# First weight piece multiplied with x as it arrives, norm applied to its outputs; constants and tile 2 loaded later

## The diff under test

Piece 0 is asked for at once, without waiting for x; pieces 1 to 3 are asked for behind the last part of tile 1's x. For both tiles, piece 0 is multiplied with x scaled by the gain alone (`ts`) as each slab arrives, beside the squares, and 1/rms is multiplied onto the two outputs; then the normed tile is written over the scaled one. The tiles alternate from piece 0 on. Products of zeros (`idle`) stand ahead of the two first products and of piece 1. The constants `c32` and the row constants are loaded three slots in, `ones` comes from a memset, and x of tile 2 is loaded in four parts, at slots 22, 25, 28 and 31, where it was one load at slot 21.

```diff
--- before.py
+++ after.py
@@ -547,11 +547,19 @@
         def f1_first():
 
             norm = Norm(0, 0, GM)
-            lag = [(0, 0), (0, 1), (0, 2), (1, 0), (1, 1)]
-            for j in range(3, NFC):
-                lag += [(0, j), (1, j - 1)]
-            lag.append((1, NFC - 1))
-            slots = [lambda h=h, j=j: up(P_GU1, j, j, xnM if h else xnF, G if h else HIDA, h == 1) for h, j in lag]
+            lag = [(0, 0), (1, 0)]
+            for j in range(1, NFC):
+                lag += [(0, j), (1, j)]
+
+            def piece(h, j):
+                if j == 0:
+                    idle(16 if h else 20)
+                    first_piece(h, xnM if h else xnF)
+                else:
+                    if (h, j) == (0, 1):
+                        idle(8)
+                    up(P_GU1, j, j, xnM if h else xnF, G if h else HIDA, h == 1)
+            slots = [lambda h=h, j=j: piece(h, j) for h, j in lag]
             lag = [(0, 0), (0, 1)]
             for j in range(2, KC):
                 lag += [(0, j), (1, j - 2)]
@@ -1017,30 +1025,32 @@
             dst = xT[:, i % 3, :, :]
             dma("sp", ch_x[i % 3], dst.rearrange("p k t -> p (k t)"), x_d[i], writes=[dst])
 
+        def load_part(i, q):
+            dst = xT[:, i % 3, 2 * q:2 * q + 2, :]
+            dma("sp", P.dma_chan(f"x{i}{q}"), dst.rearrange("p k t -> p (k t)"), x_d[i][:, 2 * q * T:(2 * q + 2) * T], writes=[dst])
+
         ubf = ub[:, :, :].rearrange("p n t -> p (n t)")
         wutv = xT[:, 2, :, :].rearrange("p k t -> p (k t)")
-        for nm, dst, src in (
-            ("c32", c32[:, :], cst_d),
-            ("pv", pv[:, :], pv_d),
-        ):
-            dma("act", P.dma_chan("su_" + nm), dst, src, writes=[dst])
+        dma("act", P.dma_chan("su_pv"), pv[:, :], pv_d, writes=[pv[:, :]])
+        memset(accb[:, :, :], 0.0)
+        memset(onesb, 1.0)
+        FR.load()
         for h in range(2):
             for q in range(4):
                 dst = xT[:, h, 2 * q:2 * q + 2, :]
                 dma("sp", P.dma_chan(f"x{h}{q}"), dst.rearrange("p k t -> p (k t)"), x_d[h][:, 2 * q * T:(2 * q + 2) * T],
                     reads=[xT[:, 0, 6:8, :]] if h else [], writes=[dst])
-            if h == 0:
-                FR.load([xT[:, 0, 0:2, :]])
         for _ in range(NF - 1):
-            FR.load([xT[:, 0, 6:8, :]])
+            FR.load([xT[:, 1, 6:8, :]])
         for nm, dst, src in (
+            ("c32", c32[:, :], cst_d),
             ("bif", bif[:, :], rowp_d[:, 0:8].partition_broadcast(128)),
             ("wif", ubf[:, 1024:1088], wif_d),
             ("bv", ubf[:, 1088:1600], rowp_d[:, 8:520].partition_broadcast(128)),
             ("wpl", ubf[:, 0:512], wpl_d),
             ("psc", ubf[:, 512:1024], rowp_d[:, 520:1032].partition_broadcast(128)),
         ):
-            dma("sp", P.dma_chan("su_" + nm), dst, src, reads=[xT[:, 0, 6:8, :]], writes=[dst])
+            later.setdefault(3, []).append(lambda nm=nm, dst=dst, src=src: dma("sp", P.dma_chan("su_" + nm), dst, src, writes=[dst]))
         memset(mhalf[:, :], -0.5, eng="pool")
         memset(Cf[:, :, :], 0.0, eng="pool")
         memset(zh[:, :, :], 0.0, eng="pool")
@@ -1048,18 +1058,40 @@
         memset(mp[:, :, :, :], 0.0, eng="pool")
         memset(vaug[:, :, :, :], 0.0, eng="pool")
         memset(vaug[:, :, :, 128:129], 1.0, eng="pool")
-        cp(cbf[:, :], c32[:, 0:384])
-        for h, dst in enumerate((xnF, xnM)):
-            first = Norm(h, h, G1)
-            steps = [first.square_pe] * KC + [lambda k=k, f=first, d=dst: f.apply(k, d) for k in range(KC)]
-            if h == 0:
-                for fn in steps:
-                    fn()
-            else:
-                for n, fn in enumerate(steps):
-                    defer(1 + n // 8, fn)
+        def idle(n):
+
+            b = mbank()
+            for _ in range(n):
+                mm(PS(b), accb[:, 0, 0:128], accb[:, 0, :], True, True)
+
+        def first_piece(h, dst):
+
+            norm = Norm(h, h, G1)
+            w = FR.at(0, P_GU1)
+            bb = (fbank(), fbank())
+            s = mbank()
+            for k in range(KC):
+                x = norm.x(k)
+                ts(dst[:, k, :], x, pcol(G1 + k), ALU.mult)
+                q = sqt[:, turn("sq", 3), :]
+                act(q, x, AF.Square)
+                for n, b in enumerate(bb):
+                    c = k * 256 + n * 128
+                    mm(PS(b), w[:, c:c + 128], dst[:, k, :], k == 0, k == KC - 1)
+                mm(PS(s), onesb, q, k == 0, k == KC - 1)
+            if h:
+                FR.release(0)
+            norm.rsqrt(s)
+            r0, r1 = turn("tmp", 3), turn("tmp", 3)
+            tt(TMPF(r0), PS(bb[0]), rs[:, h, :], ALU.mult)
+            act(TMPF(r0), TMPF(r0), AF.Silu)
+            tt(TMPF(r1), PS(bb[1]), rs[:, h, :], ALU.mult)
+            tt((G if h else HIDA)(0), TMPF(r0), TMPF(r1), ALU.mult)
+            for k in range(KC):
+                norm.apply(k, dst)
 
         def setup():
+            cp(cbf[:, 0:256], c32[:, 0:256])
             cp(wif[:, :], ubf[:, 1024:1088])
             cp(bv[:, :], ubf[:, 1088:1600])
             ts(pvh[:, 0:20], pv[:, BO:BO + 20], 0.5, ALU.mult)
@@ -1134,11 +1166,12 @@
                     low += 1
             assert low <= m0 + 30, low - m0
             begin.setdefault(m0, []).append((i, ready))
-        defer(6, setup)
+        defer(8, setup)
         for k in range(KC):
-            defer(12 + k, lambda k=k: fold(k))
-        defer(12 + KC, fold_out)
-        defer(13 + KC, lambda: load_x(2))
+            defer(14 + k, lambda k=k: fold(k))
+        defer(14 + KC, fold_out)
+        for q in range(4):
+            defer(22 + 3 * q, lambda q=q: load_part(2, q))
         prep_f1(2, 34, 1, 11)
         for n in range(NM):
             defer(50 + 3 * n, MR.load)
```

## The computation

```python
def rms_norm(x, g):
    xf = x.astype(jnp.float32)
    y = xf * lax.rsqrt(jnp.mean(xf * xf, axis=-1, keepdims=True) + NORM_EPS)
    return (y * g.astype(jnp.float32)).astype(x.dtype)

def swiglu_ffn(x, w_gu, w_down):                     # hidden width D_FF = 2816
    gate, up = jnp.split(x @ w_gu, 2, axis=-1)
    return (jax.nn.silu(gate) * up) @ w_down

for l in range(DEPTH):                               # DEPTH = 1
    x = x + 0.5 * swiglu_ffn(rms_norm(x, ffn1_norm_g[l]), ffn1_w_gu[l], ffn1_w_down[l])
    x = x + hybrid_mixer(rms_norm(x, mix_norm_g[l]), w_in[l], ...)   # mLSTM and pooling, gated, projected
    x = x + 0.5 * swiglu_ffn(rms_norm(x, ffn2_norm_g[l]), ffn2_w_gu[l], ffn2_w_down[l])
return rms_norm(x, final_norm_g)
```

## The kernel as it stood

| quantity | value |
|---|---|
| median of the three timed runs | 5502.42 us |
| lowest and highest of them | 5389.68, 5818.41 us |
| the profiled execution, its own time | 5367.98 us |
| its span (slowest core; all cores) | 5366.1 us (5349.7 to 5366.1) |
| mean granted TensorE clock, per core | 0.994 to 0.995 |
| TensorE matmul busy | 5231.2 us, 97% |
| VectorE, ScalarE, GpSimd busy | 42%, 28%, 25% |
| chain that ended last, by engine | PE 92%, DMA 3%, POOL 2% |

### Its profile

The page is one execution under the profiler, slowest core; times in us unless marked ns, Lnnn a source line. Parts: engine busy times, 40 slices in busy tenths (PEclk is TensorE's granted clock), DMA queues, the critical chain, the costliest instruction groups (busy, mean ns, idle before and its releaser), DMA issues.

```text
span 5366.1 us, 78454 instructions; the slowest of 8 cores (5349.7 to 5366.1 us)
## 1 busy us (share of the span) xinstructions
PE 5231.2 (97%) x25347; PEld 2434.8 (45%) x25854; DVE 2239.0 (42%) x3581; ACT 1520.4 (28%) x2779; POOL 1324.3 (25%) x1525
## 2 busy tenths in 40 slices
PE   8999999999999999999999999999999999999998
PEld 3344444444444444444444444444444444444443
DVE  3145555454555554545555555453221212212122
ACT  2133333423333334233333332332111212111121
POOL 0132433333323333233233232331010010101001
PEclk9999999999999999999999999999999999999999
DMA  8976566665674554545545546555333424333343
GB/s 184 183 179 192 149 198 181 178 201 170 190 206 142 185 167 163 188 156 174 193 141 185 170 161 196 164 186 172 127 118 128 135 92 142 117 128 111 122 136 123
DMA packets 209725, 863.44 MB, mean 161 GB/s; under 512 B 23728, under 2 KB 23856, under 8 KB 203184
## 3 DMA queue, kind: packets, MB, share of 16 engines
q1 hardware_dynamic: 197712, 810.94, 46.3%
q0 software_dynamic: 11328, 47.19, 6.0%
q10 hardware_dynamic: 288, 0.28, 0.0%
HBM read 803.26 MB, written 132.12 MB: 174 GB/s over the span
## 4 chain that ended last, share of the span: by engine, by line
PE 92%; DMA 3%; POOL 2%; DVE 1%; issue 1%; ACT 1%; SPq 0%; POOLq 0%; DVEq 0%; ACTq 0%
PE ps L306 91%; DMA mslot<-scr 1%; DMA fslot<-wsrc 1%; POOL ub L330 1%; DMA xT<-x 1%; PE ps L310 0%; DVE xT L334 0%; POOL acc L330 0%; DVE hid L330 0%; DMA fslot<-scr 0%; POOL ktm L330 0%; ACT sqt L327 0%; ACT ktm L346 0%; POOL uh L348 0%; ACT mix L327 0%
## 5 line engine op out<-in xcount | busy, mean ns | idle before, releaser
L306 PE MATMUL ps<-xnF,fslot 128*128 128x512 bf16 x8208 | 1904.2, 381 | 27.8 <-DVE xnF L334 7.5
L306 PEld LDWEIGHTS ps<-xnF,fslot 128*128 128x128 bf16 x8448 | 823.9, 98 | 996.4 <-issue 37.1
L306 PE MATMUL ps<-hid,fslot 128*128 128x512 bf16 x4134 | 942.0, 381 | 15.5 <-DMA fslot<-wsrc 10.8
L330 POOL TENSOR_TENSOR acc<-acc,sqt 128x512 f32<-128x512 f32 x372 | 447.0, 1201 | 2013.6 <-ACT sqt L327 1986.5
L306 PE MATMUL ps<-xnM,mslot 128*128 128x512 bf16 x4024 | 929.2, 379 | 9.4 <-DMA mslot<-scr 3.4
L330 DVE TENSOR_TENSOR hid<-tmp,ps 128x512 bf16<-128x512 f32 x528 | 362.7, 687 | 1178.2 <-PE ps L306 1003.8
L327 ACT ACTIVATE tmp<-ps 128x512 f32<-128x512 f32 x704 | 417.6, 594 | 1451.2 <-PE ps L306 1237.8
L306 PEld LDWEIGHTS ps<-hid,fslot 128*128 128x128 bf16 x4224 | 414.0, 98 | 511.9 <-issue 21.4
L306 PE MATMUL ps<-xnM,fslot 128*128 128x512 bf16 x2762 | 633.8, 379 | 4.7 <-DVE xnM L334 0.9
L334 DVE SCALAR_TENSOR_TENSOR xT<-ps,xT 128x512 f32<-128x512 f32 x384 | 265.2, 691 | 871.7 <-PE ps L306 859.4
L306 PEld LDWEIGHTS ps<-xnM,mslot 128*128 128x128 bf16 x4096 | 396.6, 98 | 464.6 <-issue 6.6
(11 more groups left out here) (100 smaller groups left out, 3106.9 us busy)
## 6 DMA issues: line engine op xcount, KB each, us to landing
fslot<-scr SPq DMA_DIRECT2D x506, 512.0 KB, 3.6
mslot<-scr SPq DMA_DIRECT2D x416, 512.0 KB, 4.6
fslot<-scr SPq DMA_DIRECT2D x192, 704.0 KB, 4.8
xs<-xT SPq DMA_DIRECT2D x64, 512.0 KB, 4.0
xT<-xs SPq DMA_DIRECT2D x16, 2048.0 KB, 10.1
out<-xT SPq DMA_DIRECT2D x60, 512.0 KB, 5.5
xT<-x SPq DMA_DIRECT2D x14, 2048.0 KB, 15.5
scr<-wsrc POOLq DMA_DIRECT2D x46, 512.0 KB, 8.9
```

Source lines behind the costliest of these rows:

```text
L306: P.op("pe", lambda e: e.matmul(out, lhsT, rhs, start=start, stop=stop), reads=[lhsT, rhs], writes=[out])
L330: P.op(eng, lambda e: e.tensor_tensor(out, in0, in1, op), reads=[in0, in1], writes=[out])
```

## A guess before measuring

TensorE was taken as the limit over the whole run (busy 97%), but not at the start; 10 us gained there less 4 us given back made 5368 about 5362 us profiled; timed forecast 5380 us, range 5340 to 5515 us.

## Measured

New time over old: 1.0039, so close to no change.

| quantity | before | after |
|---|---|---|
| median, 23 timed runs each, taken in turn | 5394.53 us | 5432.08 us |
| lowest run | 5379.28 us | 5387.9 us |
| ratio of the change to the kernel before | | 1.0039, 95% interval 1.0021 to 1.0057 |
| the profiled execution (slowest core's span) | 5367.98 (5366.1) | 5411.84 (5410.3) |

The change made the kernel slower by 0.39%, some 21 us: within 2%, but clear of the measurement's uncertainty, and on the other side of the small gain that was forecast.

What follows compares the result with a forecast made beforehand.

Steps and rivals of the forecast that it cites:

- a start 10 us earlier: Start of the pipeline: multiplying piece 0 with both tiles while x arrives removes about 10 us, never more than 21.6 us idle.
- its step from the sum at the start to the time of the slowest core: Whole run: 6 us saved net at the start takes the profiled execution from 5368 to about 5362 us, 0.1%.
- two products are done, and the third ... ends near 38 us: Start, gate and up: with piece 1 there near 34 us, the third product ends near 38 us, against 47.8 us before.
- The step on the stretch of full DMA engines: From 200 to 250 us: TensorE arriving earlier waits longer for loads, giving back 4 us of the 10.
- The strongest way to the other side: 200 to 300 us: late constants, tile 2's x and pieces crowd in, doubling waits, for 5400 us, still within 2%.

## Afterwards

### Why the prediction was wrong

The prediction was a start 10 us earlier, 4 us of it given back in the stretch of full DMA engines, 6 us saved. The kernel became 0.39% slower (1.0021 to 1.0057), some 21 us.

**Main cause of the measured loss: the clock of two cores or more.** In the profiled run cores 4 and 5 had a granted clock of 0.81 of full, between the chip's two usual levels of 1.2 and 2.4 GHz, from 56 us to 200 us, and on core 4 before that from 40 to 48 us. They ended at 5410.3 and 5405.3 us; the other six averaged 5383.0 us. In the comparison of 23 runs, eleven of the thirteen comparable runs of the change had two or four cores at a mean clock below 0.990 and took 5416.0 us on average; the two without took 5387.9 and 5395.1 us, within the runs of the kernel before (thirteen below 5409 us, 5389.4 us on average, one of them above 5395 us; the clocks of these are not recorded). Of the 23 us between the averages of the two kernels, 21 thus go with the clock and 2 are left for the schedule, as far as two runs can tell. When the two kernels were run side by side again, on two chips, the runs of the change without such cores averaged 5370.6 us (5377.1 before) and 5391.9 us (5388.2 before). There the loss as a whole was not clear of the noise either: the ratios were 1.0004 (0.9979 to 1.0029) and 1.0012 (0.9963 to 1.0061). The prediction said nothing of the clock: its step from the sum at the start to the time of the slowest core took all cores for alike, as they were in the profile before.

The Trainium skill, "TensorE: Matmul & The Clock Gate", Part 1, in "Seeing it yourself", tells of a limiter of peak current that takes a whole die to 13/16 of the clock once three of its cores run dense matmuls. The level agrees with the 0.81 here. The scope does not: in this run two cores of a die fell while the other two stayed at 1.00 under the same work, and they came back at 200 us without a pause of theirs (TensorE 100% busy from 60 to 200 us); and in four comparable runs of the change in a later comparison all eight cores had a mean clock of 0.992 to 0.994 with the same products. What the operands do to it, the zeros among them, no run here shows.

That the change makes such spells more frequent is an association. On the two chips where both kernels were run again, five of 11 comparable runs of the change had some and one of 18 of the kernel before. Outside one chip, 16 of 24 comparable runs of the change had some, on three comparisons; of the kernel before, 1 of 27 comparable runs whose clocks are recorded, nine of them on a chip where the change itself was not run. On the chip left out every kernel had them, and three variants run there (without the products of zeros, with weight pieces 1 to 3 asked for earlier, with both) took 0.9988 to 1.0001 of the kernel before. Which part of the change does it was not shown: the spells came without the zeros and with the old order of slots too.

**The step that failed in the sum: "two products are done, and the third ... ends near 38 us".** A product is the work of one weight piece with one tile, 16 matmul instructions. The step counted arrivals and products and left out what stands between them. Its arrivals were right: on core 2 x of tile 1 was there by 27.4 us (forecast near 27), and piece 1 by 34.5 us (forecast near 34). But tile 1's first product began only at 33.0 us on core 2, since VectorE was writing the normed x of tile 0 until 32.5 us (eight writes, 5.4 us). The third product ended at 45.0 us, and the fourth, now tile 1's because the tiles alternate, had to wait for a chain behind tile 1's first product: a table load 1.28 us, logarithm and exponential 1.2 us, two multiplications, another table load, silu, a multiplication, eight writes of xnM 5.4 us. It ran from 39.9 to 51.5 us. TensorE worked without a gap from 51.7 us on instead of from near 38; in the kernel before it did so from 47.8. And with the gaps between 45 and 52 us its clock fell to 0.50 (1.2 GHz) for a few us, which cost 2.6 us on average of the cores; the kernel before had nothing of this there. By equal numbers of products the change was some 6.7 us behind at 60 us, where the prediction had it 10 us ahead.

Two edits show the place. With tile 1 again one piece behind tile 0, 4.7 of those us came back, the 2.6 us of clock among them. With the write of tile 0's normed x also moved behind the scaling of tile 1's, 7.6 us did, and the start was 0.9 us ahead of the kernel before. Asking for pieces 1 to 3 earlier brought nothing: piece 2, the third one, was used up at 64.1 us against 63.0. In the profiled runs the change was still 7.8 us behind when tile 0's result was first stored (472.0 us against 464.2, cores with a mean clock of 0.990 or more); at the end of the run the schedule's part is lost in the noise, as said above.

**The step on the stretch of full DMA engines stays open.** The prediction had TensorE ahead there and gave 4 of its 10 us back. The change was never ahead, so it could not show this. The kernel with both edits led by 3.3 us when the fifteenth piece was used up, at 149 us, and trailed by 1.1 us at the twenty-first, at 196 us. That looks like 4.4 us given back, but the kernel with the first edit alone had no lead (0.3 us) and lost the same 4.4 us, and the two stayed 3.0 us apart through it. Both waited 4.1 us for weight pieces from 150 to 200 us, the change itself not at all. So the size is near the predicted 4 us by luck, and that an early lead is given back was not shown. With both edits the time came out at 0.9992 of the kernel before (0.9978 to 1.0005), with an interval that holds no difference.

**The strongest way to the other side**, doubled waits between 200 and 300 us for 5400 us, was near the measured time by luck. On core 2 the waits for newly converted weight pieces from 200 to 300 us grew from 9.1 to 11.8 us and did not double, and from 100 to 470 us they shrank from 14.3 to 11.8 us.

### What to carry to other kernels

When work is moved to run "as it comes", put every engine's queue between the arrival and the next product into the sum, table loads and rewrites included; an order that alternates two tiles makes the second tile's chain part of the path, and a lag of one piece hides it. Such a lag can cost elsewhere: here it brought 4.1 us of waits for weight pieces at 150 to 200 us. Whether a stretch with full DMA engines takes an earlier start back has to be measured with kernels that differ in the start alone: two such kernels, 2.9 us apart at 60 us, were still 3.0 us apart behind it. For differences of a few tenths of a per cent read span and clock of every core in every run, since one pair of cores at 0.81 for 150 us outweighs them.

### What the runs showed of the hardware

- In three profiled runs of the change a granted clock of 0.81 came on a pair of neighbouring cores (4 and 5 twice, 0 and 1 once), both at the same time, for 140 to 175 us within the first 430 us, with the rest of the die not at 0.81. In other runs the pairs 2 and 3 or 6 and 7 had the lower mean clock, or two pairs at once. On a core without waits the busy share stays at 100%; the clock and the number of matmul instructions show it.
- Chips differ more than the kernels do. The kernel before had no core below 0.990 in 8 of 8 and 9 of 9 comparable runs on two chips, in 9 of 10 on a third, and in none of 10 on a fourth, where its average was 5444 us against 5377 to 5393 us elsewhere.
- Twenty matmul instructions on zeros from 2.4 to 9.6 us did not keep TensorE's clock up: after a pause of some 5 us the first ones of tile 0 ran at a granted clock of 0.50 (1.2 GHz) on core 4 from 15 to 18 us.
- A scaling of VectorE that takes 0.47 us took 2.4 to 3.7 us when it ran beside memsets of GpSimd, once on each of eight cores; on core 2 it ended 0.1 us before the memsets did.
